# Mixer of a two-part block: input projections at 32 bits, output projections in three products split on VectorE, small first loads issued by ScalarE, gate matmuls on two column groups

## What was changed

Chunks 4 to 9 of `w_in` are multiplied at 32 bits straight from the ring (`by_tokens`), so their casts, their subtractions, their second ring slots and the split of the left side are gone. The remaining split weights have both low halves made by VectorE; GpSimd makes none. The sigmoid of `g_a` goes to `h` instead of `mod`. Small vectors are loaded from ScalarE's queue: seven at the start, ten after the first modulation. The two gate matmuls write at two column offsets (64 and 96), turn by turn.

```diff
     for j in range(10):
         plan[f"w_in{j}"] = g
         g += 1
-        if j >= 4:
-            plan[f"high_in{j}"] = g
-            g += 1
...
-        bif = bifs[HP:HP + NH, :]
+        GATE_AT = (64, HP)
...
-        sga = mod[:, 0:3:2, :]
+        sga = h
...
-        SPLIT = [f"w_in{j}" for j in range(4, 10)] + ["conv_out", "m_out", "w_out0", "w_out1"]
+        SPLIT = ["conv_out", "m_out", "w_out0", "w_out1"]
...
         SyncE:
-            sp.dma_start(rows2[0:8, :], vrow(a["c"])).then_inc(rows2_in, 16)
...
         GpSimd:
-                pool.tensor_tensor(low_, w, high_.bitcast(F32), ALU.subtract).then_inc(in_low2, 1)
...
+                if g == 1:
+                    load_mod(0, 2)
...
         TensorE:
-                for z in range(2):
-                    for k in range(KC):
-                        last = pe.matmul(tpb[0][HP:HP + NH, z * S:(z + 1) * S], wif[:, k, 4 * z:4 * z + 4], hT[:, k, :],
-                                         start=(k == 0), stop=(k == KC - 1))
+                for k in range(KC):
+                    for z in range(2):
+                        last = pe.matmul(tpb[0][GATE_AT[z]:GATE_AT[z] + NH, z * S:(z + 1) * S], wif[:, k, 4 * z:4 * z + 4],
+                                         hT[:, k, :], start=(k == 0), stop=(k == KC - 1))
...
-                split_products(f"w_in{j}", [(names[j], u if j < 6 else 2 * (j % 2) + u)], [u], hhi, hlo, last_use=(u == 1))
+                else:
+                    by_tokens(names[j], u if j < 6 else 2 * (j % 2) + u, u, hT, slot(g, KC, 512), KC)
...
         ScalarE:
+            act.dma_start(rows2[0:8, :], vrow(a["c"])).then_inc(rows2_in, 16)
...
             modulate(0)
-            act.copy(hhi[:, :, :], hT[:, :, :]).then_inc(lhs_high, 1)
+            act.dma_start(rows[0:31, :], a["conv_dw_w"][0]).then_inc(rows_in, 16)
...
+            act.dma_start(wif, a["w_in"][0].rearrange("(c p) n -> p c n", p=P)[:, :, 6 * DC:6 * DC + 8]).then_inc(small_in, 16)
...
-            cast_in("w_in9")
             gb(0)
...
             gb(1)
-            cast_in("conv_out", kc=CC)
+            cast_in("m_out", kc=CC)
...
         VectorE:
-            dve.tensor_tensor(hlo[:, :, :], hT[:, :, :], hhi[:, :, :].bitcast(F32), ALU.subtract).then_inc(lhs_low, 1)
-            low_first("w_in4")
             q_conv(1)
-            low_first("w_in5")
+            u_taps(12, 16)
             add_rows(2)
-            u_taps(12, 17)
-            low_first("w_in6")
-            u_taps(17, 22)
-            low_first("w_in7")
+            u_taps(16, 22)
             add_rows(3)
-            u_taps(22, 27)
-            low_first("w_in8")
-            u_taps(27, CONV_W)
+            u_taps(22, CONV_W)
             add_rows(4)
...
-            low_first("w_in9")
+            low_half("conv_out", 0, CC)
             finish(0)
+            low_half("conv_out", 1, CC)
...
             finish(2)
+            low_half("m_out", 0, CC)
...
-            low_first("m_out", CC)
+            low_half("m_out", 1, CC)
```

More of the change, by code:

```diff
@@ L364, in build @@
         f_full, fs_done, f_done, facc_full = (sem(n) for n in ("f_full", "fs_done", "f_done", "facc_full"))
-        in_high, in_low, in_low2, lhs_high, lhs_low = (
-            sem(n) for n in ("in_high", "in_low_first", "in_low_second", "lhs_high", "lhs_low"))
+        in_high, in_low, lhs_high, lhs_low = (sem(n) for n in ("in_high", "in_low", "lhs_high", "lhs_low"))
         k_rstd, k_ready = sem("k_rstd"), sem("k_ready")
@@ L520, in kxn @@
                 return w.rearrange("(c p) n -> p c n", p=P)
-            def vrow(v):
-                return v.rearrange("l (c p) -> (l c) p", p=P)
-            sp.dma_start(rows2[0:8, :], vrow(a["c"])).then_inc(rows2_in, 16)
[L526 to L531, removed]
             def ada_source(n):
@@ L553, in _ @@
             w_in(0)
[L554 to L560, removed]
-            for z in range(2):
-                sp.dma_start(bif[:, z:z + 1], a["b_if"][0, NH * z:NH * z + NH].rearrange("(h o) -> h o", o=1))\
-                  .then_inc(small_in, 16)
-            sp.dma_start(wif, kxn(a["w_in"][0])[:, :, 6 * DC:6 * DC + 8]).then_inc(small_in, 16)
             n = 4
@@ L769, in _ @@
                 root(rstd[:, 0, t:t + 1], stat[:, 0, t:t + 1], stat2[:, 0, t:t + 1], D, RMS_EPS, rstd_done)
[L770 to L774, removed]
-                pool.tensor_tensor(low_, w, high_.bitcast(F32), ALU.subtract).then_inc(in_low2, 1)
             for g in range(5):
-                if g == 2:
-                    low_second("w_in5")
                 store_rows(g)
[L781 to L784, removed]
                 if g + 2 < 5:
                     load_bias(g + 2)
-                if g == 3:
-                    low_second("w_in7")
-                    low_second("w_in8")
+                if g == 1:
+                    load_mod(0, 2)
                 if g == 2:
@@ L795, in _ @@
                         pool.dma_start(pcol[:, z, :], src.rearrange("(p k) -> p k", k=KC)).then_inc(pcol_in, 16)
-            for name in ("w_in9", "conv_out", "m_out"):
-                low_second(name, KC if name == "w_in9" else CC)
             pool.wait_ge(hm_var, 1)
@@ L804, in _ @@
             pool.dma_start(rbias[:, NG:36], a["b_re"].broadcast_to([P, NE])).then_inc(wr_in, 16)
-            low_second("w_out0")
             pool.wait_ge(merged, 1)
-            load_mod(0, 2)
             load_mod(0, 5)
-            low_second("w_out1")
             wait_x(pool, 1)
@@ L1090, in split_products @@
                 for hf in range(2):
-                    pe.wait_ge((in_low, in_low2)[hf], s_ + 1)
+                    pe.wait_ge(in_low, 2 * s_ + hf + 1)
                     w = parts_of(name, hf, kc)
@@ L1137, in _ @@
                 g = plan[f"w_in{j}"]
-                if j < 4:
-                    wait_item(pe, g)
+                wait_item(pe, g)
                 for u in range(2):
                     w_in(j, u, g, 0 if j == u == 0 else None)
-                if j < 4:
-                    owed[0] += 1
+                owed[0] += 1
                 if j == 0:
@@ L1200, in _ @@
             scores(1)
-            w_in(8, 0, None)
+            g = plan["w_in8"]
+            wait_item(pe, g)
+            w_in(8, 0, g)
             channel_sum("lnvar", usq_ready, 1, cacc)
@@ L1204, in _ @@
             scores(2)
-            w_in(8, 1, None)
+            w_in(8, 1, g)
+            owed[0] += 1
             numerator(1)
             scores(3)
-            w_in(9, 0, None)
+            g = plan["w_in9"]
+            wait_item(pe, g)
+            w_in(9, 0, g)
             numerator(2)
-            w_in(9, 1, None)
+            w_in(9, 1, g)
+            owed[0] += 1
             numerator(3)
@@ L1215, in u_ready_ @@
             def u_ready_(hf, t, k, y):
-                pe.wait_ge((lhs_high, lhs_low)[y], 2)
+                pe.wait_ge((lhs_high, lhs_low)[y], 1)
             def hm_ready_(hf, t, k, y):
-                pe.wait_ge((lhs_high, lhs_low)[y], 3 + t)
+                pe.wait_ge((lhs_high, lhs_low)[y], 2 + t)
             for t in range(TT):
@@ L1240, in merged_ready @@
                 if k == 0:
-                    pe.wait_ge((lhs_high, lhs_low)[y], 5 + 2 * hf + t)
+                    pe.wait_ge((lhs_high, lhs_low)[y], 4 + 2 * hf + t)
             for n in range(2):
@@ L1614, in _, with vrow @@
             n_tp, steps = [0], [0]
+            def vrow(v):
+                return v.rearrange("l (c p) -> (l c) p", p=P)
+            act.dma_start(rows2[0:8, :], vrow(a["c"])).then_inc(rows2_in, 16)
+            act.dma_start(rows2[8:16, :], vrow(a["c_2"])).then_inc(rows2_in, 16)
+            act.dma_start(rows2[16:17, :], a["a_subln_g_2"]).then_inc(rows2_in, 16)
+            act.dma_start(rows2[17:25, :], vrow(a["g_norm1"])).then_inc(rows2_in, 16)
+            act.dma_start(rows2[25:33, :], vrow(a["g_norm2"])).then_inc(rows2_in, 16)
+            act.dma_start(rows2[33:49, :], vrow(a["norm1_g_2"])).then_inc(rows2_in, 16)
+            act.dma_start(rows2[49:65, :], vrow(a["norm2_g_2"])).then_inc(rows2_in, 16)
             def empty(fn):
@@ L1694, in _ @@
             modulate(0)
-            act.wait_ge(nt_full, 4)
-            act.wait_ge(ht_dve, 4)
-            act.wait_ge(ht_act, 4)
-            act.copy(hhi[:, :, :], hT[:, :, :]).then_inc(lhs_high, 1)
+            act.dma_start(rows[0:31, :], a["conv_dw_w"][0]).then_inc(rows_in, 16)
+            act.dma_start(rows[31:32, :], a["conv_dw_b"]).then_inc(rows_in, 16)
+            act.dma_start(rows[32:33, :], a["conv_ln_g"]).then_inc(rows_in, 16)
+            act.dma_start(rows[33:34, :], a["conv_ln_b"]).then_inc(rows_in, 16)
+            act.dma_start(rows[34:35, :], a["m_norm_g"]).then_inc(rows_in, 16)
+            act.dma_start(rows[35:43, :], a["qk_conv_w"][0].rearrange("t (h n) -> (t h) n", h=2)).then_inc(rows_in, 16)
+            act.dma_start(rows[43:45, :], a["qk_conv_b"][0].rearrange("(h n) -> h n", h=2)).then_inc(rows_in, 16)
+            for z in range(2):
```

(52 more changed lines are left out.)

## What the kernel has to compute

```python
z = h @ w_in          # (256 x 1024) @ (1024 x 5128), h is the modulated norm of x
glu_a, glu_b, q, k, v, o, i_pre, f_pre, g_a, g_b = jnp.split(z, offs, axis=-1)
u = glu_a * jax.nn.sigmoid(glu_b)
u = causal_dwconv(u, conv_dw_w, conv_dw_b)                    # 31 taps
y_a = jax.nn.silu(layernorm(u, conv_ln_g, conv_ln_b)) @ w_conv_out
q, k = split(silu(causal_dwconv(concat([q, k]), qk_conv_w, qk_conv_b)))   # 4 taps
hm = mlstm_chunkwise(heads(q), heads(k), heads(v), i_pre + b_i, f_pre + b_f)
y_b = (norm(hm) * m_norm_g * sigmoid(heads(o))) @ w_m_out
return (sigmoid(g_a) * y_a + sigmoid(g_b) * y_b) @ w_out
```

## Baseline

| | |
|---|---|
| median of 3 runs | 1495.6 us |
| profiled execution, its own time | 1495.03 us |
| its span | 1493.2 us |
| busy PE, DVE, ACT, POOL | 89%, 44%, 29%, 15% |
| DMA over the first 9 slices of 37.3 us, GB/s | 343 407 297 322 299 113 120 245 342 |
| DMA in the expert stage (slices 12 to 21), GB/s | 417 to 428 |
| loads of 2 MB up to `w_out`, in order | 4 + 10 + 16 + 4 |

### Profiler output for the unedited kernel

The page is one execution under the profiler, slowest core; times in us unless marked ns, Lnnn a source line. Parts: engine busy times, 40 slices in busy tenths (PEclk is TensorE's granted clock), DMA queues, the critical chain, the costliest instruction groups (busy, mean ns, idle before and its releaser), DMA issues.

```text
span 1493.2 us, 19873 instructions
## 1 busy us (share of the span) xinstructions
PE 1333.5 (89%) x8135; PEld 966.6 (65%) x8135; DVE 656.5 (44%) x1017; ACT 432.6 (29%) x611; POOL 226.7 (15%) x222
## 2 busy tenths in 40 slices
PE   4998787879999889988997798899999997999997
PEld 2775566756554444444443685589999866799997
DVE  1176677552111111111112654765555575665554
ACT  2122255113000000000001545643333536443333
POOL 2021524313213211321130100000000030000000
PEclk8999799879999999999999899999999999999999
DMA  8978733687999999999999657445545756246530
GB/s 343 407 297 322 299 113 120 245 342 276 417 427 424 428 424 429 424 428 424 427 426 402 219 203 305 153 148 194 169 169 192 250 189 207 85 146 204 186 112 28
DMA packets 110681, 410.68 MB, mean 275 GB/s; under 512 B 5768, under 2 KB 50953, under 8 KB 85022
## 3 DMA queue, kind: packets, MB, share of 16 engines
q1 hardware_dynamic: 108046, 403.87, 69.4%
q0 software_dynamic: 2288, 4.93, 1.1%
q10 hardware_dynamic: 288, 1.05, 0.2%
HBM read 408.72 MB, written 1.12 MB: 274 GB/s over the span
## 4 chain that ended last, share of the span: by engine, by line
PE 57%; DMA 25%; DVE 9%; ACT 4%; issue 3%; POOL 1%; SPq 0%; DVEq 0%; ACTq 0%; POOLq 0%
DMA ring<-in_w_e_up 21%; PE bank L1505 15%; PE bank L1023 9%; PE bank L1546 8%; PE bank L1292 6%; PE bank L1061 4%; PE bank L1099 3%; DMA ring<-in_w_in 2%; PE bank L975 2%; PE bank L1326 2%; DMA ring<-in_w_ada 1%; PE bank L1304 1%; PE bank L1278 1%; ACT hT L1658 1%; PE bank L932 1%
## 5 line engine op out<-in xcount | busy, mean ns | idle before, releaser
L1292 PE MATMUL bank<-ring,hT 128*64 128x256 f32 x2048 | 231.5, 382 | 25.9 <-DMA ring<-in_w_e_up 15.3
L1292 PEld LDWEIGHTS bank<-ring,hT 128*64 128x64 f32 x2048 | 145.1, 137 | 103.3 <-DMA ring<-in_w_e_up 24.6
L2647 DVE TENSOR_TENSOR ring_low<-ring,w_high_part 128x2048 fp32r<-128x2048 f32 x66 | 150.9, 2292 | 76.3 <-ACT w_high_part L1942 75.2
L1505 PE MATMUL bank<-h_high,w_high_part 128*128 128x256 f32 x640 | 181.2, 283 | 1.5 <-DVE ring_low L2647 1.5
L1505 PE MATMUL bank<-h_high,ring_low 128*128 128x256 f32 x640 | 181.1, 283 | 0.0
L1505 PE MATMUL bank<-h_low,w_high_part 128*128 128x256 f32 x640 | 181.1, 283 | 0.0
L1942 ACT CAST w_high_part<-ring 128x2048 fp32r<-128x2048 f32 x64 | 121.3, 1902 | 59.1 <-PE bank L1546 59.1
L1326 PE MATMUL bank<-ring,phase 128*64 128x512 f32 x512 | 118.3, 604 | 18.7 <-DMA ring<-in_w_e_down 15.5
L1819 ACT ACTIVATE phase<-bank 128x256 f32<-128x256 f32 x32 | 12.3, 383 | 402.3 <-PE bank L1292 402.3
L1505 PEld LDWEIGHTS bank<-h_high,w_high_part 128*128 128x128 f32 x640 | 122.8, 192 | 2.6 <-DVE ring_low L2647 1.9
L1505 PEld LDWEIGHTS bank<-h_low,w_high_part 128*128 128x128 f32 x640 | 122.8, 192 | 0.7
(11 more groups left out here) (416 smaller groups left out, 2049.7 us busy)
## 6 DMA issues: line engine op xcount, KB each, us to landing
ring<-in_w_e_gate SPq DMA_DIRECT2D x32, 2048.0 KB, 24.2
ring<-in_w_e_up SPq DMA_DIRECT2D x32, 2048.0 KB, 23.4
ring<-in_w_e_down SPq DMA_DIRECT2D x32, 2048.0 KB, 23.2
ring<-in_ada_w SPq DMA_DIRECT2D x24, 2048.0 KB, 7.8
ring<-in_f_w_in SPq DMA_DIRECT2D x44, 1024.0 KB, 7.6
ring<-in_w_ada SPq DMA_DIRECT2D x12, 2048.0 KB, 15.5
ring<-in_f_w_out SPq DMA_DIRECT2D x22, 1024.0 KB, 5.6
ring<-in_w_in SPq DMA_DIRECT2D x10, 2048.0 KB, 13.9
```

The source lines that it names most:

```text
L1292: last = pe.matmul(sc[0][64 * n:64 * n + 64, m * 256:(m + 1) * 256], xw[:, b % 2, k, :], s[:, k, n * 256:(n + 1) * 256], start=(k == 0), s ...
L1505: last = pe.matmul(sc[m][:, u * S:(u + 1) * S], w[z][:, k, u, :], (hhi, hlo)[y][:, k, :], start=(k == 0 and z == y), stop=(k == KC - 1 and ...
L2647: dve.tensor_tensor(unit(kind, g, ring_low), unit(kind, g), hi.bitcast(F32), ALU.subtract).then_inc(w_low, 1)
```

## Expected

Up to 110 us TensorE was taken to bound the mixer, between 160 and 180 us the split, neither TensorE nor bandwidth. Gains 18.4 + 2.6 + 3.1 - 1 = 23 us gave likeliest 1472.5 us, range 1463 to 1481.

## Timing with the edit

The kernel now needs 0.8% less time.

The changed kernel takes 1483.28 us (median of 5 runs, 1482.67 to 1487.45) against 1495.6 us; the ratio is 0.992, interval 0.9905 to 0.9934. It is faster by some 12 us, about half of the 23 us that were forecast, and lies above the forecast range.

The account below looks back on a forecast made before the run.

Parts of the forecast that it names:

- the mechanism of the projections: w_in chunks from 4 on: the change removes TensorE's wait for the split and adds 2.9 us for each of six chunks.
- The gate matmuls, 6.42 us, should overlap by half: 3.1 us less: Gate matmuls before chunk 1 of w_in: half of their 6.42 us should overlap, a gain of 3.1 us.
- about 2.6 us earlier: Kernel start: the first large load, issued at 3.37 us behind seven small ones, comes about 2.6 us earlier without them.
- There remain four chunks and four pairs: From 110.4 us to the channel sum: 4 x 17.6 + 1 = 71.4 us instead of 89.8, 18.4 us less.
- The tail: Channel sum to m_out products: chunks 8 and 9 cost 5.8 us more, about 5 us of waits go; perhaps 1 us lost.
- The shift: Behind the m_out products: same work, shifted; expert loads wait for ring slots TensorE frees, so the gain reaches the end.
- The strongest opposite case named: Chunks 4 to 7: loads, not the split, set the pace and waits stay, 1507 us; slower by over 0.2%: chance 0.04.

## Review

### Why the prediction was wrong

The change was forecast to gain 23 us, 1472.5 us in a range of 1463 to 1481; it took 1483.28 us against 1495.6. The direction and the mechanism of the projections were right. The main cause of the miss is one wait that the forecast did not contain: TensorE stood idle for 10.0 us before the gate matmuls, for their 32 KB of weights, which the change had moved from SyncE's queue to ScalarE's. With that one load put back on SyncE's queue and all the rest as changed, the kernel took 1468.06 us, and the work behind the gates began 11.55 us earlier and was still 11.56 us ahead at the m_out products. That time lies inside the forecast range, but partly by luck: in the traces two further misses, of 3.3 us each, cancel.

- **The step that failed: "The gate matmuls, 6.42 us, should overlap by half: 3.1 us less", with the first large load "about 2.6 us earlier", so 5.7 us gained up to chunk 1 of w_in.** It measured 6.64 us lost: chunk 1 started at 67.87 us instead of 61.23. The forecast took the durations of the matmuls and not the arrival of what they read. The load was issued at 34.09 us, as the last of ten behind the first modulation, and needed 24.3 us. It consists of 1024 pieces of 32 bytes, and each took its turn with a packet of the 2 MB loads in the other queue (854 packets against 853 from 40 to 46 us). Fifteen of its sixteen shares had landed by 47.8 us, in time. The last one, by the times of the packets, stood behind the 2 KB rows of the other small loads until about 46 us, then needed 64 turns and landed at 58.4 us. With 32 KB of other columns read as 128 pieces, from the same queue and by the same line, the load landed at 47.4 us and the gate matmuls had nothing to wait for; they started at 48.18 us instead of 58.56.
- **The overlap itself was right.** The forecast took 3.1 us (half of 6.42 is 3.2). With the weights there in time the gate matmuls gain some 3.5 us: 3.2 us from their first to their last start against 6.7 in the kernel before. In the change as made 26 of the 32 took 5.23 us instead of 2.98, at a granted clock of 0.60 behind the idle time. That is the second part of the loss: 10.0 us of waiting and some 2.3 us of slow matmuls. The Trainium skill, "TensorE: Matmul & The Clock Gate", section "Why this matters for your kernels", says that small results placed at different multiples of 32 partitions run side by side; here the 379 ns of one matmul instruction did not change and their starts came twice as close.
- **The earlier start was nearly right.** The first large load landed 2.4 us earlier by the start of the last modulation pair ahead of chunk 0, 26.12 us instead of 28.48, for 2.6 forecast. But that pair took 3.40 us instead of 1.97, so chunk 0 began only 1.7 us earlier. With all seventeen small loads put back on SyncE's queue the channel sum came 2.9 us later than with the gate weights alone put back.
- **"There remain four chunks and four pairs", 71.4 us or 18.4 us less from the end of chunk 3 to the channel sum, was a miscount.** The wait for the split of the weights went, as forecast: TensorE was busy for 74.70 of 74.70 us from chunk 4 to the channel sum, at the full clock, and a chunk took 13.76 to 13.93 us. But five pairs of modulation weights lie there, not four: the pair after chunk 3 had run at 110.4 us in the kernel before, while TensorE waited for the left side's low part, which the chain of waits showed in its place. So 4 x 13.85 + 5 x 3.57 + 3 x 0.49 = 74.7 us; the stage from chunk 1 to the channel sum gained 15.08 us, 3.3 us less than forecast.
- **The tail was better than forecast.** From the channel sum to the m_out products 1 us of loss was expected and 2.3 us were gained: chunks 8 and 9 took 28.05 us (four rows of 7.06, 7.06, 7.06 and 6.87), and GpSimd's subtraction of 4.62 us and the casts ahead of it left the chain.
- **The shift did reach the end, as forecast.** 10.74 us at the m_out products became 12.0 us of span. In the traces of the four variants that move or reshape the small loads, the gain over the kernel before changed on this way by -3.8 to +2.6 us, so the 1.3 us lie within that spread.

The four differences add up: 12.3 us too much at the start, 3.3 too much in the middle, 3.3 too little in the tail and 1.3 too little behind it make 11 us, and 23 less 11 are the 12 us measured. The strongest opposite case named (the loads of w_in pace chunks 4 to 7, 1507 us) did not occur.

### What to carry to other kernels

When a load moves to another queue, look for what waits for it, count its pieces rather than its bytes, and see what stands ahead in its own queue and what the other queues are moving at that time: 32 KB in 1024 pieces took 24.3 us behind nine small loads and beside 2 MB loads. Put narrow loads into the queue of the large ones at the place where they are due, or issue them long before they are needed; both gave the 10 us back here. And when a chain of waits skips work that ran inside a wait, count the remaining work from the program, not from the chain.

### What the runs showed of the hardware

Two DMA queues that both had work got equal numbers of packets, whatever their size: with the gate weights loaded at the start, 561 packets with 0.02 MB on one against 563 with 4.08 MB on the other from 10 to 20 us. In these 10 us the large loads lost little (4.08 MB, against 4.25 MB in the same stretch of the changed kernel), so the small queue paid almost all of the delay: its 1024 pieces took 18.0 us, from 7.97 to 25.96 us. In one queue with the large loads, in the kernel before, 960 such pieces took 0.84 us.

A load is as late as its last share: fifteen of the sixteen shares of the gate weights had landed by 47.80 us, the last at 58.42 us.

A wait of TensorE cost more than its length: after the 10 us of idle time the matmul instructions of the gates took 631 ns instead of 379 ns until the granted clock rose from 1.2 to 2.4 GHz at 63.17 us.
